# The last three stages of a two-layer transformer kernel as one block instead of three

## The diff under test

The three stages become lists of programs, one for each engine, and one block runs them one after the other. Semaphores live as long as the block; buffers are still given back after each stage, so that the same places are used again. In place of the two borders stand waits: ScalarE waits for TensorE's last use of the scan's `h_hi` and `h_lo` (`c.used`) and for the last normed row (`y_out_done`) before the values; TensorE waits for the early low halves; in the final stage ScalarE waits for the last use of the values (`c.used`) and, row by row, for `merged_done`, and TensorE waits for the memory's low halves.

```diff
+class Scope:
+
+
+    def __init__(self, block, own):
+        self.block, self.own = block, own
+
+
 def local(c, ctx):
 
+    held, own = (ctx.block, ctx.own) if isinstance(ctx, Scope) else (ctx, ctx)
     c.stages += 1
     tag = f"{c.stages}_"
-    sb = lambda name, shape, dt=F32: ctx.enter_context(c.nc.sbuf_tensor(tag + name, shape, dt))
-    ps = lambda name: ctx.enter_context(c.nc.psum_tensor(tag + name, [P, S], F32))
-    sem = lambda name: ctx.enter_context(c.nc.semaphore(tag + name))
+    sb = lambda name, shape, dt=F32: own.enter_context(c.nc.sbuf_tensor(tag + name, shape, dt))
+    ps = lambda name: own.enter_context(c.nc.psum_tensor(tag + name, [P, S], F32))
+    sem = lambda name: held.enter_context(c.nc.semaphore(tag + name))
...
+def programs(build):
+
+    def run(c, block, stream, following, *args):
+        phase = (stream, following, c.unit, c.tile)
+        with ExitStack() as own:
+            built = build(c, Scope(block, own), phase, *args)
+        c.unit, c.tile = phase[2] + stream.rounds * stream.n, phase[3] + stream.rounds * stream.tiles
+        return built
+    return run
...
-@stage
-def scan_stage(c, ctx, places, tok, scratch, y_out, gates, y_split):
+@programs
+def scan_programs(c, ctx, phase, places, tok, scratch, y_out, gates, y_split):
...
-    block = ctx.enter_context(c.nc.Block())
...
-    @block.tensor
-    def _(pe):
+    def tensor(pe):
+        enter(c, phase)
...
-@stage
-def values_stage(c, ctx, y, split, gates, part, memory):
+    return Programs(sync, tensor, scalar, vector, gpsimd), (early_lo, y_out_done)
+
+
+@programs
+def values_programs(c, ctx, phase, y, split, scanned, gates, part, memory):
...
-    block = ctx.enter_context(c.nc.Block())
 
     class Halves:
         def ready(self, pe, k):
-            if k >= EARLY:
+            if k < EARLY:
+                pe.wait_ge(early_lo, k + 1)
+            else:
                 pe.wait_ge(lo_done, k - EARLY + 1)
...
-    @block.tensor
-    def _(pe):
+    def tensor(pe):
+        enter(c, phase)
...
-    @block.scalar
-    def _(act):
+    def scalar(act):
+        enter(c, phase)
+        act.wait_ge(c.used, c.unit)
+        act.wait_ge(y_out_done, 2 * KC)
         for k in range(EARLY, 2 * KC):
             act.activation(high[k // KC][:, k % KC, :], y[:, k, :], ACT.Copy).then_inc(hi_done, 1)
...
 
-    @block.vector
-    def _(dve):
+    def vector(dve):
+        enter(c, phase)
...
+    return Programs(sync, tensor, scalar, vector, None), (sum_done, memory.lo_done)
...
-def tail_stage(c, streams, places, parts, at, mem_h, y, gains, out):
+def tail_programs(c, held, streams, places, parts, at, mem_h, y, gains, out, valued):
...
+    merged_done, mem_done = valued
+    with ExitStack() as own:
+        ctx = Scope(held, own)
...
-        block = ctx.enter_context(c.nc.Block())
...
-        @block.tensor
-        def _(pe):
+        def tensor(pe):
...
 
-            enter(cross)
+            enter(c, cross)
             att.start_pe(pe)
+            pe.wait_ge(mem_done, 2)
             memory("k", 0, 0)
             memory("k", 0, 1)
...
 
             def split_merged(n):
+                act.wait_ge(merged_done, n + 1)
                 act.activation(heads_hi[:, n, :], y[:, n, :], ACT.Copy).then_inc(merged_hi, 1)
...
 
-            enter(cross)
+            enter(c, cross)
             act.preload_act_table_set(EXP_LN_SET)
+            act.wait_ge(c.used, c.unit)
             for n in range(4):
                 split_merged(n)
...
+    return Programs(sync, tensor, scalar, vector, gpsimd)
...
+def last_block(c, held, scan, values, tail):
+
+    end = c.unit, c.tile
+    block = held.enter_context(c.nc.Block())
+
+    @block.sync
+    def _(sp):
+        scan.sync(sp)
+        values.sync(sp)
+        tail.sync(sp)
+
+    @block.tensor
+    def _(pe):
+        scan.tensor(pe)
+        values.tensor(pe)
+        tail.tensor(pe)
+
+    @block.scalar
+    def _(act):
+        scan.scalar(act)
+        values.scalar(act)
+        tail.scalar(act)
...
+    c.unit, c.tile = end
...
+            last = ctx.enter_context(ExitStack())
             with ExitStack() as ssd:
                 y_ssd, gates = buf(ssd, "y_ssd", [P, 2 * KC, S]), buf(ssd, "gates", [P, KC, S])
                 y_split = (placed("y_ssd_lo", [P, 2 * KC, S], F32R), placed("y_ssd_early", [P, EARLY, S], F32R))
-                scan_stage(c, s_ssd, s_sout, scan_places, tok, scratch, y_ssd, gates, y_split)
+                scan, scanned = scan_programs(c, last, s_ssd, s_sout, scan_places, tok, scratch, y_ssd, gates, y_split)
                 mem_h = [placed(n, [P, KC, MEM], F32R) for n in ("mem_h_hi", "mem_h_lo")]
-                values_stage(c, s_sout, s_cross, y_ssd, y_split, gates, part, ("mem_norm_g_2", a["mem"], *mem_h))
...
+                values, valued = values_programs(c, last, s_sout, s_cross, y_ssd, y_split, scanned, gates, part, ("mem_norm_g_2", a["mem"], *mem_h))
-            tail_stage(c, (s_cross, s_gu3, s_dn3), cross_places, DOWN, at, mem_h, part,
-                       ("mix_post_g_2", "xa_pre_g_2", "xa_post_g_2", "ffn2_pre_g_2", "ffn2_post_g_2"), out)
+            tail = tail_programs(c, last, (s_cross, s_gu3, s_dn3), cross_places, DOWN, at, mem_h, part,
+                       ("mix_post_g_2", "xa_pre_g_2", "xa_post_g_2", "ffn2_pre_g_2", "ffn2_post_g_2"), out, valued)
+            last_block(c, last, scan, values, tail)
```

More of the change, by code:

```diff
@@ L2417, in scan_stage, with sync @@
     rate = lambda i, j, kind, n: tok[:, i, kind, 0:n, 2 * j:2 * j + 2].unsqueeze(3).to_broadcast([P, n, 2, SSD_P])
-    @block.sync
-    def _(sp):
+    def sync(sp):
+        enter(c, phase)
         def load_rows(p):
@@ L2780, in _, with gpsimd @@
                                       ALU.subtract).then_inc(early_lo, 1)
-    @block.gpsimd
-    def _(pool):
+    def gpsimd(pool):
+        enter(c, phase)
         pool.sem_clear(c.dead)
@@ L2791, in _ @@
             pool.tensor_tensor(y_out[:, p, :], y_out[:, p, :], zs[:, p % 2, :], ALU.mult).then_inc(y_done, 1)
-@stage
-def values_stage(c, ctx, y, split, gates, part, memory):
+    return Programs(sync, tensor, scalar, vector, gpsimd), (early_lo, y_out_done)
+@programs
+def values_programs(c, ctx, phase, y, split, scanned, gates, part, memory):
     y_low, early = split
+    early_lo, y_out_done = scanned
     low = [y_low[:, n * KC:(n + 1) * KC, :] for n in range(2)]
@@ L2911, in tail_stage @@
     mem_hi, mem_lo = mem_h
-    def enter(phase):
-        c.stream, c.following, c.unit, c.tile = phase
-    with ExitStack() as ctx:
+    merged_done, mem_done = valued
+    with ExitStack() as own:
+        ctx = Scope(held, own)
         sb, ps, sem = local(c, ctx)
@@ L3038, in root_of_x, with sync @@
             act.activation(root_x[:], root_x[:], ACT.Exp, scale=-0.5).then_inc(rooted_x, 1)
-        @block.sync
-        def _(sp):
+        def sync(sp):
             for phase in phases:
-                enter(phase)
+                enter(c, phase)
                 stream_loads(c, sp, c.stream, c.following)
@@ L3153, in _ @@
                         mean_of_y(pe, 1, 16)
-            enter(up_phase)
+            enter(c, up_phase)
             def first_gate(chunk):
@@ L3176, in _ @@
                 multiply_tile(c, pe, i, 1, 1, h)
-            enter(down_phase)
+            enter(c, down_phase)
             per = len(parts)
@@ L3504, in _ @@
                 add(pool, 4, j)
-    enter(phases[-1])
     c.unit, c.tile = unit, tile
+    return Programs(sync, tensor, scalar, vector, gpsimd)
[17 more added lines that the diff above has]
+        tail.scalar(act)
+    @block.vector
+    def _(dve):
+        scan.vector(dve)
+        values.vector(dve)
+        tail.vector(dve)
+    @block.gpsimd
+    def _(pool):
+        scan.gpsimd(pool)
+        tail.gpsimd(pool)
+    c.unit, c.tile = end
 def build_program(nc, a, out):
```

## What the kernel has to compute

```python
    xh = xs.reshape(b, s, SSD_HEADS, SSD_HEAD_DIM)
    y = _ssd_chunked(xh * dt[..., None], a * dt,
                     bm.reshape(b, s, SSD_GROUPS, SSD_STATE), cm.reshape(b, s, SSD_GROUPS, SSD_STATE))
    y = (y + ssd_D.astype(jnp.float32)[:, None] * xh).astype(x.dtype).reshape(b, s, SSD_INNER)
    yg = (y * jax.nn.silu(z)).reshape(b, s, SSD_GROUPS, SSD_INNER // SSD_GROUPS)
    y = _rmsnorm(yg, ssd_norm_g.reshape(SSD_GROUPS, SSD_INNER // SSD_GROUPS), SUBLN_EPS)
    ssd_out = y.reshape(b, s, SSD_INNER) @ w_branch_ssd
    ...
    g_attn, g_ssd = jnp.split(jax.nn.sigmoid(gate_logits + b_gate), N_BRANCH, axis=-1)
    mixed = (g_attn * attn_out + g_ssd * ssd_out) @ w_mix_out
    x = x + _rmsnorm(mixed, mix_post_g)
    ...
    kx, vx = jnp.split(_rmsnorm(mem, mem_norm_g) @ xa_w_kv, 2, axis=-1)
    ...
    xo = jnp.einsum('bhqk,bkhd->bqhd', p, vx).reshape(b, s, D_MODEL) @ xa_w_o
    x = x + _rmsnorm(xo, xa_post_g)
    x = x + 0.5 * _rmsnorm(_swiglu(_rmsnorm(x, ffn2_pre_g), ffn2_w_gu, ffn2_w_down), ffn2_post_g)
```

## The kernel as it stood

| | before |
|---|---|
| time, median of 3 runs | 2687.37 us (2686.11 to 2689.33) |
| profiled execution, time | 2690.71 us |
| profiled execution, span | 2688.9 us |
| mean granted clock of TensorE | 0.992 |
| TensorE busy with matmuls | 2602.1 us (97% of the span) |
| VectorE busy | 1363.2 us (51%) |
| ScalarE busy | 1130.4 us (42%) |
| GpSimd busy | 132.3 us (5%) |
| weights and other data moved | 252.38 MB, 94 GB/s |

### Its profile

How to read it: one execution, slowest core, us unless ns; L and a number is a source line. 1 busy time by engine, 2 the same in 40 slices (tenths; PEclk the granted TensorE clock), 3 DMA queues, 4 the chain that set the end, 5 groups by cost and what they waited for, 6 DMA issues and landing times. The chain is left out here.

```text
span 2688.9 us, 34140 instructions
## 1 busy us (share of the span) xinstructions
PE 2602.1 (97%) x12698; PEld 2139.5 (80%) x12698; DVE 1363.2 (51%) x2007; ACT 1130.4 (42%) x1757; POOL 132.3 (5%) x96
## 2 busy tenths in 40 slices
PE   7998999999999999999999999999999999999997
PEld 5886777878888888888877777888878888888887
DVE  7553543444444344443655546777744454644425
ACT  5444544333222232232555554666643443523322
POOL 1000000020000000001000000111100101000001
PEclk9999999999999999999999999999999999999999
DMA  3212111223233332223422213333332332232234
GB/s 121 71 63 75 63 63 62 94 79 102 94 101 91 93 99 94 101 92 108 146 85 68 67 64 111 113 123 118 99 105 91 119 100 76 95 99 96 92 102 124
DMA packets 74415, 252.38 MB, mean 94 GB/s; under 512 B 8401, under 2 KB 11473, under 8 KB 74177
## 3 DMA queue, kind: packets, MB, share of 16 engines
q1 hardware_dynamic: 74304, 250.89, 29.1%
HBM read 248.69 MB, written 2.16 MB: 93 GB/s over the span
## 5 line engine op out<-in xcount | busy, mean ns | idle before, releaser
L156 ACT ACTIVATE w_hi<-w_raw 128x1024 fp32r<-128x1024 f32 (+2 forms) x446 | 465.2, 1043 | 1024.3 <-PE acc L203 982.6
L201 PE MATMUL acc<-h_hi,w_hi 128*128 128x512 f32 (+1 forms) x2184 | 875.1, 401 | 18.4 <-PEq L233 9.0
L203 PE MATMUL acc<-h_hi,w_lo 128*128 128x512 f32 (+1 forms) x2184 | 846.7, 388 | 0.0
L202 PE MATMUL acc<-h_lo,w_hi 128*128 128x512 f32 (+1 forms) x2168 | 839.7, 387 | 0.0
L167 DVE TENSOR_TENSOR w_lo<-w_raw,w_hi 128x1024 fp32r<-128x1024 f32 (+2 forms) x446 | 539.7, 1210 | 533.5 <-ACT w_hi L156 533.0
L201 PEld LDWEIGHTS acc<-h_hi,w_hi 128*128 128x128 f32 x2184 | 411.6, 188 | 123.0 <-issue 37.0
L203 PEld LDWEIGHTS acc<-h_hi,w_lo 128*128 128x128 f32 x2184 | 411.2, 188 | 85.1
L202 PEld LDWEIGHTS acc<-h_lo,w_hi 128*128 128x128 f32 x2168 | 408.9, 189 | 83.1 <-issue 5.3
L201 PE MATMUL acc<-9_hid_hi,w_hi 128*128 128x512 f32 (+1 forms) x440 | 154.6, 351 | 6.2 <-DVE w_lo L167 6.2
L203 PE MATMUL acc<-9_hid_hi,w_lo 128*128 128x512 f32 (+1 forms) x440 | 153.8, 350 | 0.0
L202 PE MATMUL acc<-9_hid_lo,w_hi 128*128 128x512 f32 (+1 forms) x440 | 153.8, 350 | 0.0
(11 more groups left out here) (431 smaller groups left out, 3490.2 us busy)
## 6 DMA issues: line engine op xcount, KB each, us to landing
w_raw<-in_w_gu SPq DMA_DIRECT2D x132, 512.0 KB, 3.4
w_raw<-in_w_down SPq DMA_DIRECT2D x60, 512.0 KB, 3.6
w_raw<-in_w_ssd SPq DMA_DIRECT2D x40, 512.0 KB, 3.5
w_raw<-in_w_swa SPq DMA_DIRECT2D x28, 512.0 KB, 3.4
w_raw<-in_w_gla SPq DMA_DIRECT2D x24, 512.0 KB, 3.4
w_raw<-in_w_da SPq DMA_DIRECT2D x24, 512.0 KB, 3.4
w_raw<-in_w_ssd_out SPq DMA_DIRECT2D x24, 512.0 KB, 3.4
w_raw<-in_w_xa SPq DMA_DIRECT2D x24, 512.0 KB, 3.5
```

The source lines that it names most:

```text
L156: c.nc.scalar.activation(c.w_hi[:, k % 2, 0:chunks * P], c.raw[:, k % 2, 0:chunks * P], ACT.Copy).then_inc(c.hi_done, 1)
L201: pe.matmul(out, hi, x_hi[:, j, cols], start=first, stop=False)
L202: pe.matmul(out, hi, x_lo[:, j, cols], start=False, stop=False)
L203: return pe.matmul(out, lo, x_hi[:, j, cols], start=False, stop=final)
```

## Forecast, written ahead of the run

TensorE, busy 97% of the span, was taken as the bound; 4.5 + 3.1 = 7.6 us off 2687.4 gave 2679.8 us, stated as 2680.0 with little weight on a clock loss. The range was 2676.8 to 2683.2 us.

## Timing with the edit

The kernel needs nearly the same time, 0.19% less.

| | before | after |
|---|---|---|
| time, median of 12 runs each | 2690.02 us | 2684.74 us (2682.54 to 2688.61) |
| ratio, with 95% interval | | 0.9981 (0.9972 to 0.9990) |
| profiled execution, time | 2690.71 us | 2682.68 us |
| profiled execution, span | 2688.9 us | 2680.9 us |
| mean granted clock of TensorE | 0.992 | 0.992 |

The change gains 0.19%, about 5.3 us by the medians. One of the twelve executions of the kernel before took 5281.61 us; the median of the other eleven is 2689.33 us, and against that the gain is 4.6 us. The two spans stand 8.0 us apart, but 1.7 us of that arise before the first border is reached, in code that the change does not touch: the last gate matmul starts at 1978.91 us before and at 1977.22 us after.

What follows compares the result with a forecast made beforehand.

Steps and rivals of the forecast that it cites:

- the first border: Between the scan and the values: 2.8 us idle and 1.7 us of slow clock come back in full, 4.5 us.
- the clock behind the new wait: Before the mixing product: a possible fall of clock loses 1.5 us again; given little weight.
- second border: Between the values and the final stage: of 5.1 us lost there, 3.1 us come back.
- new wait of 1.7 us: TensorE, done with the key units at 2077.2, waits some 1.7 us before the mixing product.
- ScalarE's chain: Final stage, ahead of the third unit's low weights: moves up only by ScalarE's idle 1.77 us, ending about 2078.8 instead of 2081.9.
- VectorE's low split of the weights: Last step before the third unit's low weights are ready in the final stage, put at 1.22 us.
- the base: The whole kernel's time before the change, 2687.4 us, from which 7.6 us were taken off.
- the stages behind only shift: After the mixing product begins: the later stages are bound by TensorE and merely move earlier, with no further gain or loss.
- strongest way to no gain: At both borders ScalarE and VectorE fall behind, TensorE waits about as before; only some 2 us left, 2685.5 us.

## Looking back

### Why the prediction was right about the first border and wrong about the clock behind the new wait

The main cause of the measured gain is that the first border, the one between the scan and the values, is gone. TensorE, which is busy 97% of the span, stood still there for 2.82 us and then ran 1.7 us longer for its half clock. With both gone, the stretch from the scan's last matmul (the last of the gates) to the last values matmul fell from 92.18 to 87.51 us, by 4.67 us, in each of four profiles without that border, and with that border alone taken away the kernel was faster by a ratio of 0.9982 (0.9973 to 0.9991). The forecast for this part was 4.5 us, with no new wait: right. The timed runs alone would not rank the borders: with only the second border taken away the ratio was 0.9988 (0.9979 to 0.9997). The 4.67 us are the gain where the clock falls behind the border; it did so in both profiles that have it, and by how it came and went elsewhere, other executions may save only the 2.8 us.

The second border, between the values and the final stage, was forecast to give back 3.1 us, with a new wait of 1.7 us before the mixing product, because ScalarE's chain (weights, table load, four rows of heads, a copy, weights again) moves up less than TensorE does. The wait came, at that place and behind that chain, and measured 2.04 us. The idle time was mis-sized mainly in one term: VectorE's low split of the weights, put at 1.22 us, took 1.91 us. Counted from the last values matmul, the chain ahead of it ended 0.2 us sooner than forecast, so that the border returned 2.7 us instead of 3.1 us where the clock stayed up. The split ran while GpSimd was still at its two rows of `heads_lo`, for some 0.8 us of overlap; with GpSimd idle for all but the last 0.15 us the same split took 1.22 us in the kernel before and 1.23 us with the table load out and the rows reordered, and with only the second border gone it had the overlap again and took 1.91 us again. The trace of the kernel before already shows such a stretch: of VectorE's first two rows of `heads_lo` the first, with GpSimd idle for most of it, took 0.69 us, and the second, beside GpSimd, 1.42 us.

```profile
2076.38 0.69 DVE L3329 TENSOR_TENSOR heads_lo<-part_attn,heads_hi 128x512 fp32r<-128x512 f32 x1 [1.46 <-ACT heads_hi L3210]
...
2076.86 3.05 POOL L3490 TENSOR_TENSOR heads_lo<-part_attn,heads_hi 128x512 fp32r<-128x512 f32 x2 [130.63 <-ACT heads_hi L3210]
...
2077.34 1.42 DVE L3329 TENSOR_TENSOR heads_lo<-part_attn,heads_hi 128x512 fp32r<-128x512 f32 x1 [0.27 <-ACT heads_hi L3210]
```

The Trainium skill says in "SBUF — State Buffer", section "SBUF: two separate sides", that a VectorE operation with two inputs in SBUF and a GpSimd operation that reads SBUF exclude each other for whole instructions on a shared port pair. By that, VectorE starts its work only when GpSimd is through, at 2068.76 + 3.04 = 2071.80 us, and the split would end at 2073.02 us, an estimate; the trace, with 2072.89 us, agrees within 0.13 us. The shared pair itself no run here isolated.

The step that failed is the clock behind the new wait. The forecast named a fall of clock there, priced it at 1.5 us and gave it little weight, so that its sum had next to nothing for it. In both profiles of the full change the clock fell to 0.50 behind that wait, so that the border returned 1.05 to 1.08 us; with only the second border gone it stayed at 1.00 behind the same 2.04 us, and the border returned 2.7 us. The fall costs 1.6 us, and it should have entered the sum with a chance of at least one half: already in the kernel before, the clock had fallen behind a wait of 2.10 us and behind one of 2.71 us. With the measured stretches the sum is 4.67 + 1.05 = 5.7 us instead of 7.6 us, beside a timed gain of 5.3 us (4.6 us without the one execution of 5281.61 us). Taking away the table load and, in the same run, splitting two rows fewer ahead of the weights removed the wait, and with it the fall: the stretch behind the values went from 15.2 to 12.31 us. That is shown by one profile; the timed ratio, 0.9968 (0.9956 to 0.9980) against 0.9975 (0.9964 to 0.9985) of the full change on the same chip, agrees without proving it.

The other part of the miss is the base. The forecast took off 7.6 us from 2687.4 us, a median of three runs; the median of twelve is 2690.02 us (2689.33 us without the one of 5281.61 us), and beside the experiments that of 25 is 2689.46 us. Of the 4.7 us between the forecast of 2680.0 us and the measured 2684.74 us, 2.0 to 2.6 us are this, and the rest is the gain that was put too high. A range of 3.2 us to either side left no room for a base that was itself spread over 3.2 us.

That the stages behind only shift held: from the first mixing unit to the last pair of matmuls it is 590.62 us in the kernel before and 589.8 to 590.7 us in the profiles with one or both borders gone, but for the one with the reordered rows, 591.3 us, where the clock fell once more. The forecast's strongest way to no gain, that ScalarE and VectorE would fall behind at both borders, was half right: not at the first, and by 2.04 us at the second.

That the clock falls behind one wait and not behind another of the same length is seen without any change: behind the untouched wait of 2.8 us near 1644 us it was 0.50 in the kernel before and 1.00 in the first profile of the kernel after. The Trainium skill, in "TensorE: Matmul & The Clock Gate", section "Part 1: The HAM clock gate (the "warmup" mystery)", says that the clock gate is set by how busy TensorE has been recently. The traces agree in that each fall in the six profiles stands in or shortly behind a wait of over 1 us; what decides between two equal waits no run here isolated.

### What to carry to other kernels

A border between blocks on the bounding engine costs its idle time (here 2.82 and 3.35 us) and, behind it, often a stretch at half clock; with the borders gone, ask which chain of another engine was hidden by them, because that chain sets the new wait, and a wait of 2 us can cost nearly as much again in clock. What was off the critical path before, here a table load and two of four rows split too early, may then be worth moving. When the expected gain is 0.3%, take the base from as many executions as the change will be measured with, or widen the range by the base's own spread.

### What the runs showed of the hardware

Behind three waits of 2.1, 2.7 and 2.8 us that were the same in all six profiles, TensorE's clock fell to half in 15 of 18 cases and stayed up in 3. Behind a fourth, of 2.37 us near 451 us, it fell in five profiles and stayed up in one. By the same stretches with and without it, a fall cost 1.4 to 1.7 us. Executions of one program may differ by a few of them: the medians were 2691.65 us at a mean clock of 0.990 and 2688.57 us at 0.992 in the kernel before.

VectorE's low split of 128x1024 values took 1.91 us with some 0.8 us of it beside GpSimd's subtractions, against 1.22 us with GpSimd idle for nearly all of it. Three rows of `heads_lo` took 5.18 us on VectorE while GpSimd made three others; one such row with GpSimd idle for most of it took 0.69 us.
